# Hybrid attention layer on eight cores: norm_g loaded as one row and spread by products with ones

**Trace summary.** One profiled execution on the slowest core, in us unless ns is written; L12 is line 12 of the kernel. 1 busy time (PEld: TensorE's weight loads), 2 busy tenths in 40 slices (PEclk: granted clock), 3 DMA queues, 4 the chain that ended last, 5 costly groups with the idle time before them and its releaser, 6 DMA issues.

```text
span 295.5 us, 5229 instructions; the slowest of 8 cores (291.6 to 295.5 us)
## 1 busy us (share of the span) xinstructions
PE 255.8 (87%) x1788; PEld 228.2 (77%) x1788; DVE 178.2 (60%) x403; ACT 178.6 (60%) x516; POOL 140.6 (48%) x183
## 2 busy tenths in 40 slices
PE   0259999999999997997887993996889999999966
PEld 0215899998768997897876993996779998699966
DVE  0184546530659996995929937697457676744331
ACT  3226599762559964559799837964966474733100
POOL 1131259991001975485833628799799807200000
PEclk9999999999999999999999997899799999979968
DMA  7993720744003123422430362994700030000002
GB/s 124 282 306 130 268 90 2 238 158 142 0 2 143 50 94 143 142 73 100 135 123 1 91 195 55 209 223 136 286 0 2 2 116 28 0 3 0 2 0 71
DMA packets 17109, 30.79 MB, mean 104 GB/s; under 512 B 1595, under 2 KB 13643, under 8 KB 16027
## 3 DMA queue, kind: packets, MB, share of 16 engines
q1 hardware_dynamic: 17084, 30.47, 34.1%
HBM read 29.76 MB, written 0.70 MB: 103 GB/s over the span
## 4 chain that ended last, share of the span: by engine, by line
PE 55%; ACT 12%; POOL 12%; DMA 10%; issue 6%; DVE 3%; SPq 2%; POOLq 0%; ACTq 0%; DVEq 0%
PE ps L1323 13%; PE ps L1473 9%; PE ps L1319 7%; DMA w_raw<-in_w_chunks 6%; PE ps L1447 6%; PE ps L1420 5%; PE ps L1460 4%; DMA rel<-in_rel_bias 4%; POOL w_low L695 3%; PE ps L1262 3%; PE ps L1284 2%; POOL ssq L663 2%; POOL kw L748 2%; ACT w_high L796 2%; ACT nat L856 2%
## 5 line engine op out<-in xcount | busy, mean ns | idle before, releaser
L695 POOL TENSOR_TENSOR w_low<-w_raw,w_high 128x512 fp32r<-128x512 f32 x40 | 53.1, 1329 | 31.0 <-ACT w_high L796 28.1
L1323 PE MATMUL ps<-w_high,ht_parts 128*128 128x256 f32 (+1 forms) x384 | 53.1, 293 | 1.2 <-ACT nat L856 1.2
L1323 PEld LDWEIGHTS ps<-w_high,ht_parts 128*128 128x128 f32 x384 | 49.1, 200 | 3.1 <-ACT nat L856 1.7
L1063 DVE TENSOR_SCALAR_CACHE_REDUCE selmask<-score,topk_state 128x1024 bf16<-128x1024 f32 x33 | 44.0, 1333 | 0.8
L1323 PE MATMUL ps<-w_low,ht_parts 128*128 128x256 f32 (+1 forms) x192 | 27.0, 284 | 0.0
L1031 DVE TENSOR_TENSOR w_low<-w_raw,w_high 128x1024 fp32r<-128x1024 f32 (+1 forms) x14 | 18.4, 1356 | 13.5 <-ACT w_high L796 13.4
L994 ACT ACTIVATE attention<-attention,nmax 128x63 f32<-128x63 f32 (+4 forms) x22 | 15.9, 723 | 17.5 <-DVE nmax L1209 17.4
L783 ACT ACTIVATE junk<-ps 128x64 bf16<-128x64 f32 (+2 forms) x74 | 16.6, 242 | 16.1 <-PE ps L1323 15.6
L796 ACT ACTIVATE w_high<-w_raw 128x2048 fp32r<-128x2048 f32 x11 | 21.1, 1927 | 7.8 <-DMA w_raw<-in_w_chunks 7.8
L1323 PE MATMUL ps<-w_high,hq_parts 128*128 128x256 f32 (+1 forms) x160 | 21.8, 289 | 4.5 <-ACT nat L856 4.5
L1323 PEld LDWEIGHTS ps<-w_low,ht_parts 128*128 128x128 f32 x192 | 24.8, 196 | 0.0
(11 more groups left out here) (178 smaller groups left out, 587.5 us busy)
## 6 DMA issues: line engine op xcount, KB each, us to landing
w_raw<-in_w_chunks SPq DMA_DIRECT2D x16, 1024.0 KB, 6.9
x_in<-in_x SPq DMA_DIRECT2D x8, 512.0 KB, 4.8
attention<-line_dram SPq DMA_DIRECT2D x8, 256.0 KB, 8.0
w<-in_w_cmp SPq DMA_DIRECT2D x1, 1024.0 KB, 6.0
wo_raw<-in_w_chunks SPq DMA_DIRECT2D x1, 1024.0 KB, 4.7
w_raw<-in_w_narrow SPq DMA_DIRECT2D x1, 896.0 KB, 12.7
attention<-line_dram SPq DMA_DIRECT2D x4, 192.0 KB, 7.2
g_bcast<-in_norm_g SPq DMA_DIRECT2D x1, 512.0 KB, 8.4
```

Of the source, the lines that this page charges most:

```text
L695: nc.gpsimd.tensor_tensor(lo.bitcast(F32R), raw, hi, ALU.subtract).then_inc(s_wlo_pool, 1)
L1063: link(nc.vector.tensor_scalar(selmask[:, :], score, at, start, op, ALU.add, accum_out=into))
L1323: last = mm(bank[:, 0:w.shape[1]], h.bitcast(F32R), w, start=begin, stop=end)
```

**Old kernel.**

| what | value |
|---|---|
| time, median of 3 | 299.23 us (297.7 to 299.7) |
| profiled execution | 297.8 us, span of its slowest core (core 1) 295.5 us |
| spans of the cores | 291.6 to 295.5 us, granted clock 0.960 to 0.977 |
| busy: PE, DVE, ACT, POOL | 87%, 60%, 60%, 48% |
| DMA, mean over the span | 104 GB/s |
| chain that ended last | PE 55%, ACT 12%, POOL 12%, DMA 10%, issue 6% |

**Reference program.**

```python
def rms_norm(x, g):
    xf = x.astype(jnp.float32)
    y = xf * lax.rsqrt(jnp.mean(xf * xf, axis=-1, keepdims=True) + EPS)
    return (y * g.astype(jnp.float32)).astype(x.dtype)
...
h = rms_norm(x, norm_g[l])
proj = h @ w_in[l]          # 15 parts: queries, keys, values, gates of two head groups
o_a = dsa_attention(...)    # top-256 keys of each query, by an index score
o_b = nsa_attention(...)    # compressed, selected and window branches, gated
x = x + concat([o_a * silu(z_a), o_b * silu(z_b)]) @ w_out[l]
```

**Modification.** The gain is loaded once, as a row of 4 KB on one partition. GpSimd sets 128 values of 1.0 on that partition, TensorE multiplies them with the two halves of the row in fp32 (two turns of the PSUM banks, at the head of its list), and ScalarE copies the two results to `g_bc` between the first and the second square. TensorE's wait for the small constants now stands behind these products. The programs that built the order of the work are replaced by written lists of the same steps, with the gain at the head; only their beginning is shown.

```diff
+PROJECTIONS = """
+gain_x:0 x:0 line:0 line:1 x:1 line:2 line:3 x:2 unit:sm0 x:3 line:4 unit:sm1 split:QI0 norm:sm0 piece x:4 piece
...
-        g_bc = o_g[:, 0:D]
+        g_bc, g_row = o_g[:, 0:D], o_g[0:1, D:2 * D]
...
+        ones = junk[0:1, :, :].rearrange("p b c -> p (b c)").bitcast(F32)
...
-            n = {"x": 2, "tr": 1, "score": 2, "line": 1, "gate": 1, "compress": 2, "compress_out": 1}.get(e[0], 0)
+            n = {"x": 2, "gain_x": 2, "tr": 1, "score": 2, "line": 1, "gate": 1, "compress": 2, "compress_out": 1}.get(e[0], 0)
...
-                sp.dma_start(g_bc, bass.AP(tensor=norm_g.tensor, offset=0, ap=[[0, P], [1, D]])).then_inc(s_gain_x, 16)
+                sp.dma_start(g_row, norm_g).then_inc(s_gain_row, 16)
...
+            nc.gpsimd.memset(ones, 1.0).then_inc(s_ones, 1)
...
+            def gain_out():
+                for half in range(2):
+                    k = turn_of["gain_x", 0] + half
+                    act.wait_ge(s_tp, k + 1)
+                    nc.scalar.activation(g_bc[:, half * BANK:(half + 1) * BANK], turn_bank(k), ACT.Copy).then_inc(s_ta, 1)
...
-            for n in range(X_AHEAD):
+            square_x(0)
+            gain_out()
+            for n in range(1, X_AHEAD):
                 square_x(n)
             act.wait_ge(s_small, 16)
-            for what, n in order:
+            for what, n in order[1:]:
...
-            dve.wait_ge(s_gain_x, 16)
+            dve.wait_ge(s_ta, act_done[turn_of["gain_x", 0] + 1])
...
+            def gain_product():
+
+                pe.wait_ge(s_ones, 1)
+                pe.wait_ge(s_gain_row, 16)
+                for half in range(2):
+                    k = turn_of["gain_x", 0] + half
+                    mm(turn_bank(k), ones, g_row[:, half * BANK:(half + 1) * BANK], start=True, stop=True).then_inc(s_tp, 1)
...
-            pe.wait_ge(s_small, 16)
             for what, n in order:
-                if what == "x":
+                if what == "gain_x":
+                    gain_product()
+                elif what == "x":
+                    if n == 0:
+                        pe.wait_ge(s_small, 16)
                     x_transpose(n)
```

More of the change, by code:

```diff
@@ L102 @@
 N_OUT = D // CW
+PROJECTIONS = """
+gain_x:0 x:0 line:0 line:1 x:1 line:2 line:3 x:2 unit:sm0 x:3 line:4 unit:sm1 split:QI0 norm:sm0 piece x:4 piece
+line:5 piece unit:sm2 piece tr:sm0 norm:sm1 x:5 unit:sm3 split:QI1 tr:sm1 norm:sm2 piece x:6 piece unit:qi0 piece
+tr:sm2 norm:sm3 piece unit:sm4 tr:sm3 tr:qi0 x:7 sigmoid:0 unit:sm5 split:KC norm:sm4 piece x:8 unit:qi1 piece tr:sm4
+norm:sm5 piece unit:sm6 piece tr:sm5 tr:qi1 unit:sm7 norm:sm6 unit:kc0 norm:sm7 tr:sm6 tr:sm7 rest:kc0 score:0 score:1
+score:2 score:3 unit:kc1 score:4 score:5 score:6 score:7 out:kc0 out:kc1 gate:0 split:KS piece piece piece piece
+unit:kc2 split:QB0 piece piece piece piece out:kc2 unit:kc3 out:kc3 unit:ks0 unit:up0 split:QB1 norm:ks0 piece
+compress:0 unit:qb0 piece norm:up0 piece piece unit:qb1 unit:ks1 tr:ks0 unit:up1 tr:up0 norm:ks1 compress_out:0
+unit:ks2 norm:up1 unit:up2 norm:ks2 q_rows:qb0 unit:qa0 tr:ks1 norm:up2 unit:ks3 tr:up1 unit:up3 split:Z0 tr:ks2
+norm:ks3 q_rows:qb1 unit:qa1 tr:up2 norm:up3 unit:ks4 unit:up4 tr:ks3 norm:ks4 tr:kc0 unit:z0 tr:up3 norm:up4 unit:ks5
+unit:up5 split:Z1 tr:ks4 norm:ks5 tr:qb0 unit:ks6 tr:up4 norm:up5 unit:up6 split:KW norm:ks6 tr:qb1 unit:ks7 tr:ks5
+norm:up6 unit:up7 tr:up5 norm:ks7 q_rows:qa0 unit:z1 tr:ks6 norm:up7 unit:kw0 split:Z2 tr:up6 q_rows:qa1 unit:kw1
+tr:ks7 norm:kw0 unit:kw2 tr:up7 norm:kw1 tr:qa0 unit:kw3 split:Z3 tr:kw0 norm:kw2 piece tr:qa1 unit:kw4 piece tr:kw1
+norm:kw3 piece unit:z2 piece tr:kw2 norm:kw4 unit:kw5 tr:kw3 unit:kw6 tr:kw4 norm:kw5 unit:kw7 norm:kw6 unit:z3 tr:kw5
+norm:kw7 tr:z0 tr:kw6 tr:kw7 tr:z1
+"""
+SEARCH = """
+18-split:QA0 17-split:QA1 13-split:Z0 9-split:Z1 8-tr:qb0 7-split:KW 6-tr:qb1 3-split:Z2 1-tr:qa0 0-tr:qa1
+"""
+ATTENTION = """
+qk:0 qk:1 qk:2 qk:3 qk:4 t:0 t:1 qk:5 t:2 pv:0 t:3 pv:1 qk:6 split:O0 qk:7 t:4 pv:2 qk:8 t:5 pv:3 qk:9 t:6 pv:4 t:7
+pv:5 qk:10 split:O1 t:8 pv:6 qk:11 t:9 pv:7 t:10 pv:8 qk:12 t:11 pv:9 qk:13 t:12 pv:10 qk:14 split:O2 qk:15 t:13 pv:11
+qk:16 qk:17 t:14 pv:12 qk:18 t:15 pv:13 qk:19 t:16 pv:14 qk:20 split:O3 t:17 pv:15 qk:21 t:18 pv:16 qk:22 qk:23 t:19
+pv:17 qk:24 t:20 pv:18 qk:25 qk:26 t:21 pv:19 qk:27 qk:28 t:22 pv:20 t:23 pv:21 qk:29 t:24 pv:22 t:25 pv:23 qk:30 y:1
+t:26 pv:24 t:27 y_low:1 pv:25 qk:31 t:28 out_b:0 pv:26 t:29 out_b:1 pv:27 t:30 pv:28 t:31 pv:29 t:32 pv:30 pv:31 pv:32
+y:0 y_low:0
+"""
 N_CHUNKS = CH_O0 + N_OUT
@@ L288, in hybrid_layer @@
         ps = ctx.enter_context(nc.psum_tensor("ps", [P, 8, BANK], F32))
-        s_small, s_gain_x, s_oh, s_cmps, s_causal, s_lined = (sem(n) for n in (
-            "s_small", "s_gain_x", "s_oh", "s_cmps", "s_causal", "s_lined"))
+        s_small, s_oh, s_cmps, s_causal, s_lined = (sem(n) for n in (
+            "s_small", "s_oh", "s_cmps", "s_causal", "s_lined"))
         s_ncst = sem("s_ncst")
+        s_gain_row, s_ones = sem("s_gain_row"), sem("s_ones")
         s_x = [sem(f"s_x{b}") for b in range(N_XIN)]
@@ L368, in hybrid_layer @@
             last_unit[chunk_of(u)] = n
-        split_after = {("sm", 1): [CH_QI0], ("sm", 3): [CH_QI1], ("sm", 5): [CH_KC], ("kc", 2): [CH_QB0], ("up", 0): [CH_QB1],
-                       ("up", 3): [CH_Z0], ("up", 5): [CH_Z1], ("up", 6): [CH_KW], ("kw", 0): [CH_Z2], ("kw", 3): [CH_Z3]}
         NORMED = ("sm", "ks", "kw", "up")
[L376 to L415, removed]
@@ L416, in hybrid_layer, with event @@
-        order += [("tr", ("z", 0))] + [e for _, e in due] + [("tr", ("z", 1))]
+        CHUNK_NAMES = {"SM": CH_SM, "QI0": CH_QI0, "QI1": CH_QI1, "KC": CH_KC, "QB0": CH_QB0, "QB1": CH_QB1, "KS": CH_KS,
+                       "QA0": CH_QA0, "QA1": CH_QA1, "Z0": CH_Z0, "Z1": CH_Z1, "KW": CH_KW, "Z2": CH_Z2, "Z3": CH_Z3,
+                       "O0": CH_O0, "O1": CH_O0 + 1, "O2": CH_O0 + 2, "O3": CH_O0 + 3}
+        def event(text):
+            what, _, of = text.partition(":")
+            if what in ("unit", "rest", "norm", "tr", "out", "q_rows"):
+                u = (of[:-1], int(of[-1]))
+                return what, unit_no[u] if what in ("unit", "rest") else u
+            if what == "split":
+                return what, CHUNK_NAMES[of]
+            return what, int(of or 0)
@@ L418, in hybrid_layer @@
+        order = [event(e) for e in PROJECTIONS.split()]
         outs = [units[n] if what == "unit" else n for what, n in order
@@ L511, in hybrid_layer @@
             at_bank = (at_bank + n_banks) % 4
[L513 to L526, removed]
+        N_PT, SUM_LAG = 4, 3
         OUT_B = N_OUT * CW // BANK
[L529 to L532, removed]
+        events = [event(e) for e in ATTENTION.split()]
         att_turns = [e for e in events if e[0] in ("t", "y", "out_b")]
@@ L713, in _ @@
                     root_x(n + X_AHEAD)
-                    if pieces:
-                        split(*pieces.pop(0))
                 elif what == "unit":
@@ L721, in _ @@
                         root_unit(unit)
-                    if pieces:
-                        split(*pieces.pop(0))
                 elif what == "split" and n in LOW_POOL:
                     pieces += [(n, piece) for piece in range(POOL_PIECES)]
-                    while pieces and n in (CH_KS, CH_QB0):
-                        split(*pieces.pop(0))
-                elif what in ("score", "norm", "line") and pieces:
+                elif what == "piece" and pieces:
                     split(*pieces.pop(0))
@@ L1110, in search @@
                                                op1=ALU.mult).then_inc(s_sel, 1)
-            between_steps = {18: [("split", CH_QA0)], 17: [("split", CH_QA1)], 13: [("split", CH_Z0)], 9: [("split", CH_Z1)],
-                             8: [("tr", ("qb", 0))], 7: [("split", CH_KW)], 6: [("tr", ("qb", 1))], 3: [("split", CH_Z2)],
-                             1: [("tr", ("qa", 0))], 0: [("tr", ("qa", 1))]}
+            between_steps = {}
+            for step in SEARCH.split():
+                bit, _, e = step.partition("-")
+                between_steps.setdefault(int(bit), []).append(event(e))
             in_search = [e for es in between_steps.values() for e in es]
-            dve.wait_ge(s_gain_x, 16)
+            dve.wait_ge(s_ta, act_done[turn_of["gain_x", 0] + 1])
             for n in range(X_AHEAD - 1):
```

**Predicted.** The prediction took the loads to set the pace in the first 18 us: 299.2 - 4.2 = 295.0 us, a little left to later waits, giving 295.3 us, range 293.6 to 297.6.

**Effect.** Run time went down by 1.1%.

| | before | after |
|---|---|---|
| time, median of 15 | 298.83 us | 295.77 us |
| ratio to before, 95% interval | | 0.9887 (0.9855 to 0.9919) |
| mean span of the 8 cores in the profile | 293.34 us | 290.26 us |
| line products start, mean of the cores | 17.79 us | 15.37 us |

The change makes the kernel 1.1% faster. The ratio leaves disturbed runs out, so it is not exactly that of the medians. The profile before is of core 1, the one after of core 4, each the slowest; so cores are compared by means over all eight, read from each core's timeline.

The account below looks back on a forecast made before the run.

Parts of the forecast that it names:

- a load queued ahead of rel: Kernel start: rel, last small load before the line products, queues behind the 512 KB gain load; TensorE's unbroken run begins at 18.09 us.
- the repeated load costs more than its bytes: Slices from 4.5 to 9 us: 128 repetitions of one row take about 4.4 us, against 1.7 us at 306 GB/s.
- The alternative given in the prediction: Slow slices are start-up of the queue, not the gain's: only 1.7 us go, 297.5 us; no separate chance given.
- that term: Landing of rel, ahead of the line products: about 4.2 us earlier, near 13.8 us, with a single 4 KB gain row.
- the shift reaches the end: After the line products start: TensorE works without gaps, later loads wait for it, so the 4.2 us reach the kernel's end.
- the two products which spread the gain are off the path: Kernel start: products about 3.59 us, gain ready near 9.5 us, first tile's transposes end near 12.8 us, before line products at 13.8.

**Why the prediction was right, and where its size was not.**

**The main cause: a load queued ahead of rel.** TensorE's unbroken work begins with the line products (one_hot times rel), and these wait until rel, a load of 2 KB with all the first loads ahead of it in one queue, has landed. With the gain loaded as one row they start at 15.37 us instead of 17.79 us (means of the cores), and the time falls by 1.1%, ratio 0.9887. With the products kept and the 128-fold load put back they start at 18.11 us, and the gain is gone: ratio 1.0045 (1.0006 to 1.0084). With the 128-fold load kept and only rel and its table issued earlier, the kernel was as fast as with the change, 0.9877 (0.9823 to 0.9930). Part of the delay by the loads ahead falls on the issue of rel: SyncE issued it at 5.35 us before and at 3.90 us after, and the line products started 12.44 and 11.47 us after that (means). The Trainium skill, "DMA: Bandwidth & Descriptors", section "Queues, rings and completion order", says that each DMA engine consumes the descriptors of a queue in ring order; the trace agrees, in that 2 KB landed about 12 us after their issue, before the change and after it. The prediction took 11.76 us for the time that rel was waited for; it is the time from its issue to its landing, and TensorE waited 5.09 us of it in that core. Its sum does not use the figure.

**The claim that the repeated load costs more than its bytes: right as a mean, but not in every core.** The prediction read it from slices at 55, 142 and 152 GB/s and called the DMA engines 90% busy in them; in the first of the three they were 60 to 70% busy. In the queue of the changed kernel, 128 different rows in that place delayed the line products by 0.94 us (16.31 us), the same row 128 times by 2.74 us (18.11 us). From 4.5 to 9 us, the stretch in question, the DMA engines moved 168 GB/s with the repetition and 245 with different rows (means). These are one execution each; with the repetition the starts spread over 4 us, and two of the eight cores moved 247 and 204 GB/s and lost little, so the 1.8 us between the two kernels is a rough size. The times do not separate them: 1.0045 (1.0006 to 1.0084) with the repetition, 0.9986 (0.9941 to 1.0032) with different rows. Both lie about 0.7% above the sum of the 0.9887 of the change and what the later start adds, while the mean spans of the profiled executions (293.04 and 290.61 us, against 290.26 us with the change alone) follow the starts. Where this 0.7% comes from is open. The alternative given in the prediction, that the thin slices are only the queue's start-up and 1.7 us go, falls with the starts as the whole cause, but part of it holds, as the next point shows.

**The size of that term: too large.** The prediction took 4.2 us off the landing of rel, from the 4.4 us between the landing of the first tile and that of the gain in one core. It measured 2.42 us. It had put the whole thin stretch from 4.5 to 9 us down to the repetition, but without the load the slices from 4.5 us still moved only 145, 217 and 259 GB/s in the profiled core, and the stretch 218 GB/s as a mean, against 138 before. A count of bytes shows the rest. Before, the cores loaded at a mean of 135, 200 and 310 GB/s in 0 to 6, 6 to 10 and 10 to 14 us; after, at 152, 267 and 276. Without the 0.52 MB of the gain that is 1.09 MB before and 1.98 MB after at 10 us, a lead of 0.89 MB, or 2.9 us at 310 GB/s; at 14 us it is 2.33 and 3.08 MB, 0.75 MB, or 2.4 us. So the lead was 2.9 us at its best, and the slower slices after 10 us took half a microsecond back. Why those slices are slower was not tried.

**The claim that the shift reaches the end: right.** The steps stand 2.42 us earlier at the first projection, 2.41 us at the top-k search, and 2.41 us at the compression products, 100 us into the kernel. With a load of 127 rows added to the changed kernel, which delayed the line products by 17.85 us, the delay was 17.84 us at that point and the mean span 17.14 us longer.

**The claim that the two products which spread the gain are off the path: right as far as it was seen.** They take 3.75 us and the first tile is transposed by 11.84 us, while the line products wait for rel until 15.99 us in that core. Without them and their copies the line products started at 15.04 us, and 100 us into the kernel it was 0.11 us ahead; the ratio 0.9834 (0.9772 to 0.9896) isn't separable from 0.9887, so a small price is not ruled out. The prediction, worked out on core 1, had the products start at 5.3 us and the gain ready near 9.5 us; in that core they started at 5.00 us and the first tile was scaled at 9.42 us.

**The total came out closer than its main term.** 295.3 us was forecast and 295.77 us measured, but the forecast leaned on 4.2 us where the start gave 2.42 us, so the closeness is in part luck. The kernel before, too, measured 298.83 us in place of the 299.2 us that the forecast set out from. The mean span of the profiled executions fell by 3.08 us, 0.67 us more than the shift at 100 us, and the interval of the ratio, 0.81% to 1.45%, is 2.4 to 4.3 us. What the later part adds, or whether it adds anything, is not settled.

**What to carry to other kernels.**

When the first long run of work waits for the last of several loads in one queue, every load issued ahead of it is on the path, also one whose own user has slack; take it away, make it smaller, or issue it behind. Issuing the small load earlier did as much here as taking the big one away (ratios 0.9877 and 0.9887) and needed no products; the two together were not tried. A constant that all partitions share can come as one row and be spread by a product with ones, if TensorE would be idle at that moment. Before a thin stretch of the DMA rate is charged to one load, look whether the stretch stays when the load's bytes are replaced by others, and read several cores, not only the slowest.

**What the runs showed of the hardware.**

- One 4 KB row read 128 times was slower than 128 rows of 4 KB: 220 against 271 GB/s from 6 to 10 us as means of the cores, with the engines as busy. On one engine the two were equal, 25 to 27 GB/s; so it may be the many simultaneous readers of one place that cost, which was not tried. It does not hit every core: two of eight moved 284 and 243 GB/s in that window with the repeated row, and with rel issued earlier in the kernel before, two moved 258 and 248 GB/s from 4.5 to 9 us and the other six 147 to 190. Why is open.
- A load onto 127 partitions ran at 25 to 27 GB/s with a mean busy share of the 16 DMA engines of 0.06, and put off rel, which stood behind it, by about 18 us against the kernel without that load. The Trainium skill, "DMA: Bandwidth & Descriptors", section "Why a DMA increments its semaphore by 16 and not by 1", says that 127 partitions go to one engine, since the number of engines has to divide the slowest dimension; the runs agree, and 128 partitions in the same place did not do this.
